# GpSimd makes the low part of seventeen weight units of each mixing stage

## What was changed

For the mixing units 19 to 35 of each layer (34 units in all) the subtraction that makes the low part is issued by GpSimd instead of VectorE, after the same wait for the high part. It counts on a semaphore of its own, lo_pool. TensorE, and SyncE before it loads a raw buffer again, wait on the semaphore of the engine that makes the unit in question. Operands, buffers, rings and the order of everything else are the same.

```diff
+def lo_on_pool(u):
+
+    k = u % LAYER_UNITS
+    v = k - FFN_UNITS
+    return 19 <= v < 36
+
+
+def lo_count(u, on_pool):
+
+    return sum(1 for i in range(u + 1) if lo_on_pool(i) == on_pool)
...
+        lo_pool = sem("lo_pool")
...
+        def wait_lo(eng, u):
+
+            if lo_on_pool(u):
+                eng.wait_ge(lo_pool, lo_count(u, True))
+            else:
+                eng.wait_ge(lo_ready, lo_count(u, False))
...
             def load(l, k):
                 u = unit_of(l, k)
                 if u >= RAW:
-                    sp.wait_ge(lo_ready, u - RAW + 1)
+                    wait_lo(sp, u - RAW)
...
+            for u in range(DEPTH * LAYER_UNITS):
+                if lo_on_pool(u):
+                    pool.wait_ge(hi_ready, u + 1)
+                    pool.tensor_tensor(w_lo[:, u % RING, :], w_raw[:, u % RAW, :],
+                                       w_hi[:, u % RING, :].bitcast(F32), ALU.subtract).then_inc(lo_pool, 1)
...
             def lo_parts(l, k):
 
                 u = unit_of(l, k)
-                if u >= DEPTH * LAYER_UNITS:
+                if u >= DEPTH * LAYER_UNITS or lo_on_pool(u):
                     return
                 dve.wait_ge(hi_ready, u + 1)
                 dve.tensor_tensor(w_lo[:, u % RING, :], w_raw[:, u % RAW, :],
...
-                        pe.wait_ge(lo_ready, unit_of(l, FFN_UNITS + p) + 1)
+                        wait_lo(pe, unit_of(l, FFN_UNITS + p))
```

More of the change, by code:

```diff
@@ L1336, in wait_unit @@
                 def wait_unit(k):
-                    pe.wait_ge(lo_ready, unit_of(l, k) + 1)
+                    wait_lo(pe, unit_of(l, k))
                 def gate_up(k, part, j, t, first=False, between=None):
@@ L1668, in _ @@
                                 for p_ in (34, 35):
-                                    pe.wait_ge(lo_ready, unit_of(l, FFN_UNITS + p_) + 1)
+                                    wait_lo(pe, unit_of(l, FFN_UNITS + p_))
                                     out_unit(p_, t)
```

## The computation

```python
def token_mixing(u, w_in, sinks, cmp_pos, cmp_w1, cmp_w2, w_branch, w_out, rel_bias):
    ...
    y_a = swa_sink_attention(proj("a_q"), proj("a_k"), proj("a_v"), sinks, rel_bias[:, :A_HEADS])
    y_b = nsa_attention(proj("b_q"), ...)
    y_c = stick_breaking_attention(proj("c_q"), proj("c_k"), proj("c_v"))
    gates = jax.nn.sigmoid(proj("merge_gate")).reshape(bsz, s, N_BRANCH, D_MODEL)
    merged = (gates[:, :, 0] * (y_a @ w_branch[0]) + gates[:, :, 1] * (y_b @ w_branch[1])
              + gates[:, :, 2] * (y_c @ w_branch[2]))
    return merged @ w_out

def reference(...):
    c_act = jax.nn.silu(c)
    for l in range(DEPTH):
        mod = (c_act @ ada_w[l] + ada_b[l]).reshape(bsz, N_SUB, 3, D_MODEL)
        x = sandwich(x, mod, 0, ..., lambda h: swiglu(h, ...), FFN_RES)
        x = sandwich(x, mod, 1, ..., lambda h: token_mixing(h, ...), 1.0)
        x = sandwich(x, mod, 2, ..., lambda h: swiglu(h, ...), FFN_RES)
    return x
```

## Where the time went without the edit

| | |
|---|---|
| time, median of 3 runs | 1479.91 us (1478.48 to 1481.26) |
| profiled execution | 1479.51 us, span 1477.7 us |
| TensorE matmul busy | 1369.8 us (93%) |
| VectorE busy | 994.6 us (67%) |
| ScalarE busy | 714.9 us (48%) |
| GpSimd busy | 1.2 us |
| chain that ended last | TensorE 73%, VectorE 11%, ScalarE 9%, issue 4%, DMA 2% |

### Its profile

One profiled execution on the slowest core, in us unless ns is written; L12 is line 12 of the kernel. 1 busy time (PEld: TensorE's weight loads), 2 busy tenths in 40 slices (PEclk: granted clock), 3 DMA queues, 4 the chain that ended last, 5 costly groups with the idle time before them and its releaser, 6 DMA issues.

```text
span 1477.7 us, 18579 instructions
## 1 busy us (share of the span) xinstructions
PE 1369.8 (93%) x7413; PEld 1152.2 (78%) x7413; DVE 994.6 (67%) x1411; ACT 714.9 (48%) x954; POOL 1.2 (0%) x9
## 2 busy tenths in 40 slices
PE   3799999999998898999989999989999889899998
PEld 2688888998776686888877888889977668778886
DVE  5677875587877655677745887656788766555453
ACT  3434434454676446343455343364466754543432
POOL 0000000000000000000000000000000000000000
PEclk9999999999999999999989999999999999999999
DMA  9898983844454443788817998637334545265550
GB/s 343 311 317 296 318 306 96 220 128 141 146 200 171 154 159 127 267 284 270 275 57 239 313 317 306 220 112 207 143 115 143 210 160 171 68 228 188 195 176 29
DMA packets 207813, 300.29 MB, mean 203 GB/s; under 512 B 11847, under 2 KB 153935, under 8 KB 205680
## 3 DMA queue, kind: packets, MB, share of 16 engines
q1 hardware_dynamic: 204760, 296.49, 59.2%
q10 hardware_dynamic: 2968, 2.62, 0.6%
HBM read 298.00 MB, written 1.07 MB: 202 GB/s over the span
## 4 chain that ended last, share of the span: by engine, by line
PE 73%; DVE 11%; ACT 9%; issue 4%; DMA 2%; SPq 1%; ACTq 0%; DVEq 0%
PE ps L1289 22%; PE ps L1291 22%; PE ps L1290 22%; ACT w_hi L556 3%; DVE w_lo L823 2%; PE ps L1302 2%; PE ps L1363 1%; DMA arena<-in_ada_w 1%; DVE arena L1269 1%; ACT arena L669 1%; PE ps L1328 1%; DVE arena L861 1%; DVE arena L879 1%; ACT arena L666 1%; DVE arena L1176 1%
## 5 line engine op out<-in xcount | busy, mean ns | idle before, releaser
L823 DVE TENSOR_TENSOR w_lo<-w_raw,w_hi 128x2048 fp32r<-128x2048 f32 x204 | 466.3, 2289 | 177.4 <-ACT w_hi L556 176.5
L556 ACT ACTIVATE w_hi<-w_raw 128x2048 fp32r<-128x2048 f32 x204 | 389.6, 1910 | 169.9 <-PE ps L1291 149.7
L1289 PE MATMUL ps<-w_hi,h_hi 128*128 128x512 f32 (+2 forms) x1056 | 412.0, 390 | 32.1 <-DVE h_lo L869 28.1
L1290 PE MATMUL ps<-w_lo,h_hi 128*128 128x512 f32 (+2 forms) x1056 | 403.5, 382 | 0.0
L1291 PE MATMUL ps<-w_hi,h_lo 128*128 128x512 f32 (+2 forms) x1056 | 403.4, 382 | 0.0
L1289 PEld LDWEIGHTS ps<-w_hi,h_hi 128*128 128x128 f32 x1056 | 203.8, 193 | 72.0 <-issue 36.8
L1291 PEld LDWEIGHTS ps<-w_hi,h_lo 128*128 128x128 f32 x1056 | 203.1, 192 | 38.5
L1290 PEld LDWEIGHTS ps<-w_lo,h_hi 128*128 128x128 f32 x1056 | 203.7, 193 | 34.9
L1289 PE MATMUL ps<-w_hi,act_hi 128*128 128x512 f32 x480 | 190.2, 396 | 0.0
L1291 PE MATMUL ps<-w_hi,act_lo 128*128 128x512 f32 x480 | 188.8, 393 | 0.0
L1290 PE MATMUL ps<-w_lo,act_hi 128*128 128x512 f32 x480 | 188.7, 393 | 0.0
(11 more groups left out here) (190 smaller groups left out, 1318.8 us busy)
## 6 DMA issues: line engine op xcount, KB each, us to landing
w_raw<-in_w_in SPq DMA_DIRECT2D x104, 512.0 KB, 4.5
arena<-in_ada_w SPq DMA_DIRECT2D x48, 1024.0 KB, 7.5
w_raw<-in_ffn_w_gate SPq DMA_DIRECT2D x88, 512.0 KB, 3.8
w_raw<-in_ffn_w_up SPq DMA_DIRECT2D x88, 512.0 KB, 5.0
w_raw<-in_ffn_w_down SPq DMA_DIRECT2D x88, 512.0 KB, 4.4
arena<-in_ada_w SPq DMA_DIRECT2D x24, 512.0 KB, 6.4
w_raw<-in_w_branch SPq DMA_DIRECT2D x24, 512.0 KB, 4.7
arena<-in_ada_w SPq DMA_DIRECT2D x16, 768.0 KB, 6.9
```

The costliest lines, as they stand in the source:

```text
L556: act.activation(w_hi[:, u % RING, :], w_raw[:, u % RAW, :], ACT.Copy).then_inc(hi_ready, 1)
L823: dve.tensor_tensor(w_lo[:, u % RING, :], w_raw[:, u % RAW, :], w_hi[:, u % RING, :].bitcast(F32), ALU.subtract).then_inc(lo_ready, 1)
L1289: pe.matmul(out_, lh, rh, start=first, stop=False, skip_group_check=True)
L1290: pe.matmul(out_, lh, rl, start=False, stop=False, skip_group_check=True)
```

## Expected

The prediction took TensorE to bound the kernel. To 1479.9 us it added 4.6 us, the mask coming 2.3 us later in each layer, for 1484.5 us; it predicted 1484 us, with a range from 1471 to 1494 us.

## Timing with the edit

The edit cost 1.4% of the run time.

The changed kernel takes 1500.82 us (median; 1499.93 to 1501.89) against 1479.74 us before (1478.48 to 1481.26): 21.1 us slower, a ratio of 1.0142 with a 95% interval of 1.0125 to 1.016. The profiled execution has a span of 1500.1 us.

What follows compares the result with a forecast made beforehand.

Steps and rivals of the forecast that it cites:

- GpSimd's time: Length of GpSimd's subtraction: no row gave it; bounded below by VectorE's 2.29 us, estimated at about twice that, 4.6 us.
- the mask chain of the stick-breaking jobs: Long wait in each layer: VectorE starts L1269 at about 454.2 instead of 451.85 us, mask 2.3 us later; 4.6 us.
- no other place sets the end: Rest of the kernel: nothing added to the sum; only the later mask in each layer counted, 4.6 us.
- the clock, which the sum left out: TensorE's granted clock: the prediction had no term for it.
- the other jobs: Their products with the causal mask: each loses some 0.2 us, mostly where TensorE has other work; nothing in the sum.
- the low parts come in time: TensorE and the loads: low parts needed some 25 us after they start, so even a slow GpSimd leaves both alone.
- The other side: VectorE loses nothing to GpSimd and other job chains shorten by about 2 us per layer: 1472 us; faster had 0.32.

## Looking back

### Why the prediction was wrong

The prediction was a slower kernel, 1484 us with a range from 1471 to 1494 us; the way was right and the size was not: 1500.8 us, 21.1 us slower instead of 4.6 us.

**Main cause.** GpSimd's subtraction reads SBUF for 4.5 to 5.8 us, and an operation of VectorE with two operands in SBUF stands until it is done (or the other way round): two additions at the last merging of each layer took 4.26 and 4.35 us instead of 0.69 us. TensorE then waits longer, and its clock stood at half more often: of the 22.4 us that the traced span grew by, 13.5 us are the same matmuls taking longer (1.6 of them at the end of the kernel, where the change has no part). With GpSimd's subtractions replaced by writes of zeros that took 5.5 us, signalled on the same semaphore, the kernel took 1473.7 us, 7.0 us less than the kernel before. That rules out the rest of the hand-over as the cause: the semaphore, the later low part, the later release of the raw buffers. The Trainium skill ("SBUF — State Buffer", Who interferes with whom) says that an instruction of VectorE with two SBUF inputs contends with a GpSimd instruction that reads SBUF, not with one that only writes it. The traces agree: two modulation sums took 8.86 us beside the subtraction and 4.81 us beside the writes.

**Step: GpSimd's time.** The estimate was 4.6 us, twice VectorE's 2.29 us. The trace has a shortest of 4.52 us, a median of 4.61 us and a mean of 4.86 us. The Trainium skill ("GPSIMD Engine Reference", Elementwise — side-by-side cycle accounting) states 4497 ns for a two-input addition of 2048 float32 elements; the shortest here, 4516 ns, agrees. Right.

**Step: the mask chain of the stick-breaking jobs.** It was said to come 2.3 us later in each layer, since a modulation sum would stand behind GpSimd. The high part of mixing unit 26, which waits on it, came 2.3 us later relative to unit 24's in each layer, and TensorE's waits for the mask grew by 2.4 and 2.3 us. Right in size. The working had a slip: from the start that it gives for GpSimd, 448.9 us, 4.6 us lead to 453.5 us and a delay of 1.7 us; its 454.2 us follows only if GpSimd starts when the first of two modulation sums ends, at 449.7 us. The trace shows that course: the first sum ran, GpSimd waited for it, and the second sum stood behind GpSimd.

**Step: no other place sets the end.** Here the prediction failed. Its sum had the delay of the mask chain, 4.6 us, as its only term. It looked for what TensorE already waited for and priced the collisions there; it didn't ask which of VectorE's operations elsewhere would be stretched and how much slack they had. At the last merging of each layer two additions of 0.69 us became 4.26 and 4.35 us long. Their slack was used up, and TensorE waited 1.9 us for the merged block, where it had waited for nothing. With GpSimd making the low parts of mixing units 31 to 35 only, five in each layer, the kernel lost 12.4 us; with units 19 to 30 only, it lost 7.2 us. The larger part of the loss begins at a place where the trace of before showed no wait at all. With only the last two units of each layer on GpSimd it still lost 6.6 us.

**Step: the clock, which the sum left out.** The one new wait was priced at its own length. But the granted clock of TensorE fell to half (1.2 GHz of 2.4) in more stretches: behind the 1.9 us wait the windows 540 to 550 and 550 to 560 us had 0.83, where the same work had 1.00 before. In the stretch of the output products and the boundary behind them in layer 1 (40.5 us before) the half clock took 3.4 us before and 13.7 us after; TensorE was busy 4.6 us longer with the same 176 matmuls and idle 1.9 us longer, 6.5 us together (4.0 and 1.9 us in layer 2). So about two thirds of the loss there are matmuls that took longer, which goes with the half clock. It does not fall for certain. A run with nothing on GpSimd, in which VectorE did 5.14 us of idle work ahead of the last merging, had the same wait (1.8 us) with the clock at 1.00 behind it, and there the stretch grew by 3.3 us only, 1.5 us of it longer matmuls. With only the last two units of each layer on GpSimd the stretch grew by 6.5 us in the first layer and by 3.1 us in the second.

**Step: the other jobs.** Their products with the causal mask were put at 0.2 us each, mostly where TensorE has other work, and the sum had nothing for them. The products lost 0.14 us each (mean 0.70 us instead of 0.56, first layer). But with the five units back on VectorE whose subtraction lay over a modulation sum or a merging addition, the 24 others still cost 6.3 us: the traces have 1.6 and 2.2 us in the jobs of the two layers, and 1.2 and 0.6 us behind them, at half clock in part. Small operations stood too: in the change a scaling of 128x2 elements took 1.85 us at 410.49 us instead of 0.17 us. Leaving this term out of the sum was wrong.

**Step: the low parts come in time.** TensorE waited nowhere for GpSimd's low parts, and ScalarE's waits for the raw buffers' loads in the first mixing stage stayed at 10.2 us (10.4 before). Right.

**The other side.** It was put at 1472 us, if VectorE lost nothing to GpSimd and the other jobs' chains also got shorter. The run in which GpSimd only writes comes near to that case: it took 1473.7 us, and its jobs took 3.9 us less in the first layer and 4.7 us less in the second.

**Left open.** The kernel before took from 1478.8 to 1488.5 us beside the two runs of the last merging (idle work on VectorE; the last two units on GpSimd); this was not traced to a cause, and it makes their small differences uncertain. How much of the clock's loss is due to which wait was not separated further. Nor is it shown why that stretch of output products and boundary held 13.7 us of half clock in five of the six cases in which GpSimd made the last units' low parts (6.8 us in the sixth), and 6.8 us in both cases with idle work on VectorE instead; each case is one layer of one trace.

### What to carry to other kernels

Before work goes to GpSimd, list every operation of VectorE with two SBUF operands that can lie over it, on the critical path or not, and compare GpSimd's whole time with the slack of each; here the offload freed 2.29 us a time and could cost 4.6 us. A place where TensorE waits for nothing today can have only a few microseconds of slack, and it is there that the larger loss arose. Price a new TensorE wait at more than its own length: a wait of 1.8 to 1.9 us cost 2.5 to 6.6 us here, by the granted clock behind it.

### What the runs showed of the hardware that was not expected

- A wait for the other engine's reads shows as a long instruction, not as idle time: the 128x512 addition was 0.69 us or 4.19 to 4.37 us long, with nothing else changed about it.
- GpSimd's writing is not free either. Writing zeros to 128x2048 elements took 1.81 us, and under it VectorE's scaling of 128x2 elements in SBUF took up to 1.27 us instead of 0.17 us. Its neighbours with an operand in PSUM stretched as well when they lay right behind one. The timeline of VectorE in the run with the writes:

```profile
401.23 0.81 DVE L1048 TENSOR_SCALAR jst<-jst 128x2 f32<-128x2 f32 x1
401.31 0.73 DVE L1039 TENSOR_TENSOR arena<-ps,bias 128x128 f32<-128x128 f32 x1
...
410.68 1.07 DVE L1048 TENSOR_SCALAR jst<-jst 128x2 f32<-128x2 f32 x1
...
418.92 1.27 DVE L1048 TENSOR_SCALAR jst<-jst 128x2 f32<-128x2 f32 x1
```

The first two end together, at 402.04 us, just after a write of GpSimd's ended at 402.01 us; alone, the second takes 0.28 us. That kernel was faster than the kernel before all the same, by 7.0 us.
